# Meta keys of a pair of heads: rounded and remainder rows of the turned probabilities in one rounded product with block-diagonal values

### Which function is being tuned?

```python
SEQ = 256; META = 16; HEAD_DIM = 64; DEPTH_2 = 2
# window attention; the dense and the neighbourhood kind end the same way
p = jnp.exp(s - m)
p = (p / (jnp.sum(p, axis=-1, keepdims=True) + jnp.exp(sk - m))).astype(v.dtype)
o = (jnp.einsum('bnhgqm,bmhd->bnqhgd', p[..., :META], vm)
     + jnp.einsum('bnhgqk,bnkhd->bnqhgd', p[..., META:], vb))
```

### Which lines change?

For the meta keys of a pair, the scaled probabilities are written three times side by side (96 columns instead of 32) and turned together. VectorE copies the turned rows into a rounded tile, and overwrites rows 32 to 63 with the remainder (exact minus rounded). The values get a tile of the same 96 rows: rounded, rounded, remainder, each block-diagonal over the two heads. One rounded product of 96 rows and 128 output channels then opens the sum in PSUM and gives, for both heads, rounded x rounded, rounded values x remainder, and remainder values x rounded; the four products of the real keys follow in float32. The two float32 products of the meta keys, and the memsets of the rows that they read as zero, go. The plain meta values stay in v_tok for the queries of the meta tokens.

```diff
@@ -169,7 +169,8 @@
 M_OWN = M_SEL16 + 64
 M_TAB = M_OWN + P
 MV = 2 * META
-VS = SEQ + 3 * META
+PARTS = 3 * MV
+VS = SEQ + PARTS
 M_MA = M_TAB + 4 * L
 M_PICK = M_MA + 3 * L
 NM = M_PICK + 2 * P
@@ -225,14 +226,17 @@
         G = sb("G", [P, GATE_T, L])
         v_tok = sb("v_tok", [P, 3, 6 * P])
         S_all = sb("S_all", [P, 8 * ST])
-        PT = sb("PT", [P, 1024 + 512])
+        PT = sb("PT", [P, 1024 + 3 * P])
         att = sb("att", [P, 44])
         biasB = sb("biasB", [P, 2, 2, L])
         rstd = sb("rstd", [P, L])
         col = sb("col", [P, NC])
         mat = sb("mat", [P, NM])
         small = sb("small", [P, 256])
-        p_meta = sb("p_meta", [P, 2, 2, MV])
+        p_meta = sb("p_meta", [P, 2, 2, PARTS])
+        pt_meta = sb("pt_meta", [P, SEQ], F32R)
+        v_meta = sb("v_meta", [P, 6 * P], F32R)
+        v_part = sb("v_part", [P, P])
         router_w = sb("router_w", [P, KD, 20])
         slot_tok = sb("slot_tok", [P, BLOCKS, SEQ], F32R)
         PS = ctx.enter_context(nc.psum_tensor("PS", [P, 8, 512], F32))
@@ -261,7 +265,6 @@
         S4 = S_all[:, 0:8 * ST].rearrange("p (u b q t) -> p u b q t", u=2, b=2, q=2)
         Sm = G[:, 21, :]
         PT_b = [PT[:, 0:512], PT[:, 512:1024]]
-        PT2 = PT[:, 1024:1536]
         PTm, PTm2 = Gf[:, 22 * L:22 * L + 256], Gf[:, 22 * L + 256:22 * L + 384]
         q_meta = Gf[:, 22 * L + 384:22 * L + 512].rearrange("p (a b) -> p a b", a=2)
         minp, sump, snkp, denp = (att[:, 8 * i:8 * i + 8] for i in range(4))
@@ -1733,7 +1736,7 @@
                             vs = vstage[i % 2]
                             pe.transpose(PS[:, b, 0:P], vs[:, 0:P], ident)
                             pe.transpose(PS[:, b, P:2 * P], vs[:, P:2 * P], ident)
-                            mm = pe.transpose(PS[0:3 * META, b, 2 * P:3 * P], vs[:, 2 * P:VS], ident)
+                            mm = pe.transpose(PS[0:PARTS, b, 2 * P:3 * P], vs[:, 2 * P:VS], ident)
                         elif what == "sumC":
                             pe.wait_ge(c_squared, l * 5 + 5)
                             for e in range(5):
@@ -1793,22 +1796,21 @@
 
                         pe.wait_ge(o_lo_done, l * PAIRS + p)
                     for qt in range(2):
-                        mm = pe.transpose(PS[0:MV, 7, qt * P:(qt + 1) * P], p_meta[:, p % 2, qt, :], ident)
+                        mm = pe.transpose(PS[0:PARTS, 7, qt * P:(qt + 1) * P], p_meta[:, p % 2, qt, :], ident)
                     mm.then_inc(turned1_out, 1)
 
                 def pv(p):
 
                     typ, t, _, _ = pair_tiles(p)
                     pe.wait_ge(probsT_dve, l * (2 * PAIRS) + 2 * p + 2)
+                    vc = v_column(typ, t, 0)
+                    pe.matmul(PS[:, 7, 0:SEQ], v_meta[0:PARTS, vc:vc + P], pt_meta[0:PARTS, :], start=True, stop=False,
+                              skip_group_check=True)
                     for kt in range(2):
                         for b in range(2):
                             vc = v_column(typ, t, b)
-                            pe.matmul(PS[64 * b:64 * b + 64, 7, 0:SEQ], v_tok[:, kt, vc:vc + 64],
-                                      PT_b[b][:, kt * SEQ:(kt + 1) * SEQ], start=(kt == 0), stop=False)
-                    for b in range(2):
-                        vc = v_column(typ, t, b)
-                        mm = pe.matmul(PS[64 * b:64 * b + 64, 7, 0:SEQ], v_tok[:, 2, vc:vc + 64], PT2[:, 0:SEQ],
-                                       start=False, stop=True)
+                            mm = pe.matmul(PS[64 * b:64 * b + 64, 7, 0:SEQ], v_tok[:, kt, vc:vc + 64],
+                                           PT_b[b][:, kt * SEQ:(kt + 1) * SEQ], start=False, stop=(kt == 1), skip_group_check=True)
                     mm.then_inc(pv_out, 1)
 
                 def m_scores(m):
@@ -2307,7 +2309,6 @@
                 if c == 19:
                     mix_probs(3)
                 if c == 21:
-                    step(dve.memset(v_tok[MV:2 * MV, 2, :], 0.0))
                     pool_mix_lo()
                     o_norms(1)
                 if c == 22:
@@ -2480,11 +2481,6 @@
                     big_find()
                 if q == 0 and u >= 5 and u % 4 == 1:
                     y_rest((u - 5) // 4)
-                if q == 2 and u in (6, 7):
-                    r = MV if u == 6 else 2 * MV
-                    step(dve.memset(PT2[r:2 * r, 0:SEQ], 0.0))
-                if q == 2 and u == 9:
-                    step(dve.memset(v_tok[2 * MV:4 * MV, 2, :], 0.0))
                 if q == 2 and u == 11:
                     dve.memset(biasB[:, :, :, SEQ:L], 0.0).then_inc(setup_done, 1)
                 if u == 6 and q == 1:
@@ -2542,8 +2538,8 @@
                         dve.scalar_tensor_tensor(dst, ps, 0.125, rstd[:, 0:n], ALU.mult, ALU.mult).then_inc(out_free, 1)
                     elif kind == "v":
                         step(dve.tensor_tensor(dst, ps, rstd[:, 0:n], ALU.mult))
-                        dve.tensor_copy(vstage[i % 2][:, L:VS].rearrange("p (r k) -> p r k", r=2),
-                                        dst[:, SEQ:L].unsqueeze(1).to_broadcast([P, 2, META])).then_inc(out_free, 1)
+                        dve.tensor_copy(vstage[i % 2][:, L:VS].rearrange("p (r k) -> p r k", k=META),
+                                        dst[:, SEQ:L].unsqueeze(1).to_broadcast([P, PARTS // META - 1, META])).then_inc(out_free, 1)
                     else:
                         dve.tensor_tensor(dst, ps, rstd[:, 0:n], ALU.mult).then_inc(out_free, 1)
                     for k in ROPE_AT.get(t, []):
@@ -2565,8 +2561,12 @@
                         if what == "v":
                             step(dve.tensor_copy(v_tok[:, 0:2, i * P:(i + 1) * P],
                                                  PS[:, b, 0:2 * P].rearrange("p (k c) -> p k c", k=2)))
-                            dve.tensor_tensor(v_tok[0:3 * META, 2, i * P:(i + 1) * P], PS[0:3 * META, b, 2 * P:3 * P],
-                                              mat[0:3 * META, M_OWN:M_OWN + P], ALU.mult)\
+                            vc, low = slice(i * P, (i + 1) * P), slice(2 * MV, PARTS)
+                            step(dve.tensor_copy(v_tok[MV:MV + META, 2, vc], PS[MV:MV + META, b, 2 * P:3 * P]))
+                            step(dve.tensor_tensor(v_meta[0:PARTS, vc], PS[0:PARTS, b, 2 * P:3 * P],
+                                                   mat[0:PARTS, M_OWN:M_OWN + P], ALU.mult))
+                            step(dve.tensor_tensor(v_part[low, :], PS[low, b, 2 * P:3 * P], mat[low, M_OWN:M_OWN + P], ALU.mult))
+                            dve.tensor_tensor(v_meta[low, vc], v_part[low, :], v_meta[low, vc].bitcast(F32), ALU.subtract)\
                                .then_inc(aux_free, ax.up())
                         elif what == "sumC":
                             dve.tensor_scalar(G[:, 8, :], PS[:, b, 0:L], 1.0 / HD, EPS, ALU.mult, ALU.add)\
@@ -2657,8 +2657,12 @@
                 def turned1(p):
 
                     dve.wait_ge(turned1_out, l * PAIRS + p + 1)
+                    low = slice(MV, 2 * MV)
+                    dve.tensor_copy(pt_meta[0:PARTS, :], PS[0:PARTS, 7, 0:SEQ]).then_inc(dve_step, st.up())
                     dve.tensor_copy(PT_b[1], PS[:, 6, 0:512]).then_inc(probsT_dve, 1)
-                    dve.tensor_copy(PT2[0:MV, 0:SEQ], PS[0:MV, 7, 0:SEQ]).then_inc(probsT_dve, 1)
+                    dve.wait_ge(dve_step, st.now)
+                    dve.tensor_tensor(pt_meta[low, :], PS[low, 7, 0:SEQ], pt_meta[low, :].bitcast(F32), ALU.subtract)\
+                       .then_inc(probsT_dve, 1)
 
                 def gate_out(j):
 
@@ -2881,8 +2885,10 @@
                     for b in range(2):
                         i = 4 * (s % 2) + 2 * b
                         tile = S4[:, s % 2, b, :, 0:SEQ]
-                        pool.tensor_tensor(p_meta[:, s % 2, :, META * b:META * b + META], S4[:, s % 2, b, :, SEQ:L],
-                                           denp[:, i:i + 2].unsqueeze(2).to_broadcast([P, 2, META]), ALU.mult)
+                        parts = p_meta[:, s % 2, :, :].rearrange("p q (r k) -> p q r k", k=MV)
+                        pool.tensor_tensor(parts[:, :, :, META * b:META * b + META],
+                                           S4[:, s % 2, b, :, SEQ:L].unsqueeze(2).to_broadcast([P, 2, PARTS // MV, META]),
+                                           denp[:, i:i + 2].unsqueeze(2).unsqueeze(3).to_broadcast([P, 2, PARTS // MV, META]), ALU.mult)
                         pool.tensor_tensor(tile, tile, denp[:, i:i + 2].unsqueeze(2).to_broadcast([P, 2, SEQ]),
                                            ALU.mult).then_inc(probs_ready, 1)
                     if s < 5:
@@ -2923,9 +2929,9 @@
     p = np.arange(P)
     for t in range(3):
         c[p, M_SEL16 + 19 * t + p // 64] = 1.0
-    for b in range(2):
-        c[META * b:META * b + META, M_OWN + 64 * b:M_OWN + 64 * b + 64] = 1.0
-    c[MV:MV + META, M_OWN:M_OWN + P] = 1.0
+    for x in range(PARTS // META):
+        b = x % 2
```

(3 more changed lines are left out.)

### What does the profiler show before the change?

One profiled execution on the slowest core, in us unless ns is written; L12 is line 12 of the kernel. 1 busy time (PEld: TensorE's weight loads), 2 busy tenths in 40 slices (PEclk: granted clock), 3 DMA queues, 4 the chain that ended last, 5 costly groups with the idle time before them and its releaser, 6 DMA issues.

```text
span 1625.7 us, 33790 instructions
## 1 busy us (share of the span) xinstructions
PE 1613.0 (99%) x12606; PEld 1535.6 (94%) x12606; DVE 1185.9 (73%) x2000; ACT 910.8 (56%) x1501; POOL 315.6 (19%) x347
## 2 busy tenths in 40 slices
PE   9999999999999999999999999999999999999998
PEld 8898888899999998989999999999999898999998
DVE  7678888886655787868866657665568786887754
ACT  5567888854444566555544444444456665554543
POOL 1031222210002116424300010000103653520001
PEclk9999999999999999999999999999999999999999
DMA  8455999845555543435555555555545343565554
GB/s 290 141 186 190 334 349 368 297 151 173 175 173 177 163 154 119 142 109 165 189 174 175 173 170 181 171 177 171 179 159 176 120 156 120 180 196 189 183 184 139
DMA packets 88507, 301.59 MB, mean 186 GB/s; under 512 B 9553, under 2 KB 16721, under 8 KB 88017
## 3 DMA queue, kind: packets, MB, share of 16 engines
q1 hardware_dynamic: 84048, 295.93, 54.2%
q10 hardware_dynamic: 4352, 4.20, 0.9%
HBM read 298.74 MB, written 1.34 MB: 185 GB/s over the span
## 4 chain that ended last, share of the span: by engine, by line
PE 97%; DVE 1%; ACT 1%; DMA 0%; issue 0%; SPq 0%; DVEq 0%; ACTq 0%
PE PS L1160 25%; PE PS L1162 25%; PE PS L1161 25%; PE PS L1626 3%; PE PS L1625 3%; PE PS L1624 3%; PE PS L1806 1%; PE PS L1770 1%; PE PS L1780 1%; PE PS L1790 1%; PE PS L1810 1%; PE PS L1169 1%; PE PS L1570 0%; PE PS L1171 0%; PE PS L1170 0%; PE PS L1349 0%
## 5 line engine op out<-in xcount | busy, mean ns | idle before, releaser
L1969 DVE TENSOR_TENSOR w_lo<-raw,w_hi 128x1024 fp32r<-128x1024 f32 x486 | 611.2, 1262 | 200.1 <-ACT w_hi L614 139.7
L1160 PE MATMUL PS<-x_hi,w_hi 128*128 128x272 f32 (+1 forms) x2320 | 672.8, 290 | 3.0 <-DVE x_lo L1974 1.7
L1162 PE MATMUL PS<-x_hi,w_lo 128*128 128x272 f32 (+1 forms) x2320 | 662.8, 286 | 0.0
L1161 PE MATMUL PS<-x_lo,w_hi 128*128 128x272 f32 (+1 forms) x2320 | 660.9, 285 | 0.0
L1160 PEld LDWEIGHTS PS<-x_hi,w_hi 128*128 128x128 f32 x2320 | 437.0, 188 | 9.2 <-issue 4.5
L1161 PEld LDWEIGHTS PS<-x_lo,w_hi 128*128 128x128 f32 x2320 | 437.9, 189 | 0.3
L1162 PEld LDWEIGHTS PS<-x_hi,w_lo 128*128 128x128 f32 x2320 | 437.1, 188 | 0.0
L614 ACT ACTIVATE w_hi<-raw 128x1024 fp32r<-128x1024 f32 x326 | 339.9, 1054 | 140.5 <-PE PS L1162 124.7
L618 ACT ACTIVATE w_hi<-raw 128x1024 fp32r<-128x1024 f32 x160 | 169.8, 1061 | 224.1 <-PE PS L1162 224.1
L1160 PE MATMUL PS<-a_hi,w_hi 128*128 128x272 f32 (+1 forms) x1024 | 292.3, 285 | 0.0
L1162 PE MATMUL PS<-a_hi,w_lo 128*128 128x272 f32 (+1 forms) x1024 | 292.2, 285 | 0.0
(11 more groups left out here) (406 smaller groups left out, 1884.0 us busy)
## 6 DMA issues: line engine op xcount, KB each, us to landing
raw<-stream SPq DMA_DIRECT2D x486, 512.0 KB, 3.5
G<-stream SPq DMA_DIRECT2D x60, 512.0 KB, 5.4
biasB<-rpbz ACTq DMA_DIRECT2D x16, 256.0 KB, 3.8
G<-b1mats SPq DMA_DIRECT2D x2, 1024.0 KB, 7.3
raw<-stream SPq DMA_DIRECT2D x6, 256.0 KB, 6.0
h<-xT SPq DMA_DIRECT2D x4, 272.0 KB, 4.7
mat<-mats SPq DMA_DIRECT2D x1, 1080.0 KB, 5.0
out<-qk SPq DMA_DIRECT2D x3, 256.0 KB, 2.5
```

The source lines that it names most:

```text
L1160: pe.matmul(ps, hi, rh, start=first, stop=False)
L1161: pe.matmul(ps, hi, rl, start=False, stop=False)
L1162: return pe.matmul(ps, lo, rh, start=False, stop=last)
L1969: dve.tensor_tensor(w_lo[:, slot, :], raw_at(n) if isinstance(n, int) else raw[:, slot, :], w_hi[:, slot, :].bitcast(F32), ALU.subtract).t ...
```

### How long did it take before?

| | |
|---|---|
| time, median of 3 (lowest to highest) | 1627.16 us (1625.73 to 1628.2) |
| profiled execution, its own time | 1627.5 us |
| its span in the profile | 1625.7 us, 33790 instructions |
| granted TensorE clock, mean | 0.998 |
| TensorE matmul busy | 1613.0 us (99%) |
| VectorE busy | 1185.9 us (73%) |
| ScalarE busy | 910.8 us (56%) |
| GpSimd busy | 315.6 us (19%) |
| TensorE in the chain that ended last | 97% |

### What did the forecast say?

TensorE was taken to bound the kernel in the stretch of the pairs (busy 20.00 of 20.00 us). 1627.2 - 8.2 (pairs) + 0.5 (value tiles) = 1619.5 us, 1615.5 to 1625.0 in 8 of 10 cases.

### Faster or slower?

The kernel needs nearly the same time, 0.39% more.

| | before | after |
|---|---|---|
| time, median | 1627.3 us (6 runs, 1625.73 to 1628.2) | 1633.24 us (6 runs, 1631.93 to 1636.1) |
| ratio after / before | | 1.0039, 95% interval 1.0028 to 1.0049 |
| profiled execution: time, span | 1627.5, 1625.7 us | 1631.93, 1630.1 us |
| VectorE busy | 1185.9 us (73%) | 1215.3 us (75%) |
| TensorE in the chain that ended last | 97% | 88% |

The kernel became 0.39% slower, where 0.5% faster was forecast. From the page of the kernel after: its head and the chain that ended last. TensorE has fewer matmuls and less busy time, and VectorE, 1% of the chain before, now has 9% of it.

What follows compares the result with a forecast made beforehand.

Steps and rivals of the forecast that it cites:

- TensorE's gain in one pair: Product of probabilities and values: four meta-key records (0.46 us) go, one rounded product (0.12 us) comes; net 0.34 us a pair.
- The turning of 96 instead of 32 columns: Turning of the meta columns on TensorE: keeps two instructions of the same 128 columns, so nothing was added.
- the subtraction fits behind the turning: Behind each pair's turning on VectorE: one more subtraction, about 0.4 us plus a short drain, fits in 0.9 us.
- 8.7 us for a pair: VectorE in the pairs: with 0.45 us more in some 8.7 us a pair it stays below TensorE.
- most of it is absorbed: Value stretch: most of VectorE's added work on the value tiles is absorbed, as weight splits run three chunks ahead.
- allowance 0.5 us: Value stretch: 0.5 us added to the forecast time for VectorE's added work that is not absorbed.
- 0.8 us a value tile: VectorE at each value tile: three more operations, at most 0.28 us each, with drains about 0.8 us.
- 5 us asked where 2.6 us are idle: VectorE in the value stretch, busy 8.72 of 10.00 us: six tiles in a row ask some 5 us, 2.6 idle.
- all on the chain that sets the end: Pairs on TensorE: 0.34 us a pair, times 24, gives 8.2 us, all shortening the chain that sets the end.
- The strongest way to the other side: VectorE without reserve in value stretch and behind turnings: twelve tiles at 0.8 us cost 9.6 us, end 1629 us; slower 0.06.

### Why was the prediction wrong?

**The main cause.** The kernel became 0.39% slower since the change gives VectorE three more small operations for each of the six value tiles of a layer, in a stretch where it had almost no time left: between the first value tile and the operand that TensorE asked for first it was idle for 2.6 of 22.7 us in the first layer and 1.9 of 22.5 us in the second, and the change adds over 7 us in each. Added alone to the kernel before, this value side cost 10.6 us (1637.4 against 1626.8 us). Taken out of the change, with the new product kept, the kernel took 1622.8 us, 0.23% faster than before. The exchange of products is a gain of 4 us; the preparation of its operands loses more.

**What was right: TensorE's gain in one pair.** The forecast took away four float32 records of 0.115 us and added one rounded product of 0.12 us, 0.34 us a pair. From the gate's last product to the first instruction behind the pair's product it went from 1.66 to 1.35 us, 0.31 us; undisturbed pairs come every 8.95 us instead of 9.26 us. The turning of 96 instead of 32 columns cost TensorE nothing that shows: two products in 0.38 us both times.

**Right in most pairs: the subtraction fits behind the turning.** In the pair looked at it ended at 624.74 us and TensorE asked at 625.14 us. In the last pair of each layer it did not fit, and TensorE came to the value products 0.4 us later than without it. Its other cost is indirect, see below. (The forecast had 8.7 us for a pair; before the change most took 9.25 to 10.3 us.)

**The step that failed: "most of it is absorbed", allowance 0.5 us.** It has two faults.

First, the size. The forecast had 0.8 us a value tile, three operations of 0.28 us. From the tile's copy to the next split of weights it took 0.66 us before and 1.7 to 2.0 us after, so 1.0 to 1.3 us were added, over 7 us a layer. One part is that operations which depend on each other, or which the code makes wait for each other, run end to end: in the old form the split of weights started 0.21 us after the start of the 0.28 us masking, and now each of the last four takes its full length and 0.02 to 0.04 us more. The other part goes with GpSimd. The last subtraction, whose two operands both lie in SBUF, took 0.28 us in the second and fifth tile of the first layer, where GpSimd was idle, and 0.51 to 0.52 us in the other four, where it began in the middle of a rotation on GpSimd (565.66 to 566.43 us for the one that began at 566.06). The two masking operations just ahead of it, of the same or more partitions and with one operand in PSUM, took 0.29 us under the same rotation. The traces show this in every tile of both layers; no run took GpSimd's work away. The Trainium skill, page "SBUF — State Buffer", section "SBUF: two separate sides", has it that VectorE with two SBUF inputs and GpSimd hold a port pair one at a time; by that rule the trace agrees, with 0.52 against 0.28 us.

Second, the reserve. The forecast itself had 5 us asked where 2.6 us are idle, and trusted the weight splits, which run three chunks ahead, to absorb the difference. It took them for what TensorE would ask of VectorE first. It was another: the small product that spreads the reciprocal roots of branch C (the dense attention), three chunks behind the last value tile's turning, whose operand VectorE makes in program order behind all the value work. Before, that operand was ready at 588.6 us and the product ran at 590.5 us: a margin of 1.95 us. From the first value tile to the start of the operation that makes the operand it took 22.7 us before and 27.8 us after, 5.0 us more, so the margin was gone and TensorE stood for 2.7 us, in each of the two layers. With this product asked for one chunk later, and no operation less, the kernel took 1627.9 us instead of 1633.2 us. The value stretches were then still 2.0 and 2.5 us longer than before. 1.0 us of this in each layer is a new wait at the first scores, which the move itself may have made; most of the rest are waits for value tiles (0.4 us in the first and 0.7 us in the second layer) and for a weight split (0.3 us in each), which show VectorE late at other places too.

**The clock, which the forecast left out.** In the first layer's value stretch TensorE ran at the full rate (2.4 GHz) until it stood for 2.7 us at this product. 1.3 us after it began again its products came every 0.23 us instead of 0.12 us for over 3 us, and the granted clock of the stretch from 590 to 600 us was 0.83: the lower level is 1.2 GHz. The price can be read in the second layer: of two kernels with the same wait there, the change had a full clock behind it and the kernel before with only the value side added had a fallen one (0.66 in the stretch from 1255 to 1260 us). They took 42.5 and 44.2 us for the stretch, 1.7 us. The change's own runs spread from 1631.9 to 1636.1 us, and their mean clock goes down in the same order, from 0.997 to 0.994; the runs before spread over 2.5 us only. One fall of this length stands in the first block of both profiled executions too, near 30 us before and near 75 us after, so only the later ones go with the change. The Trainium skill, page "TensorE: Matmul & The Clock Gate", section "What's actually happening", describes a gate that sets the rate by how busy the array has been recently. The trace agrees in three of the four pauses of 2.7 us that these two kernels have, with a half rate behind them; behind the fourth the rate stayed full.

**The second term that came out smaller: 8.2 us, "all on the chain that sets the end".** The 24 pairs at 0.31 us would give 7.4 us; the kernel without the added value operations gained 4.0 us, and without the subtraction behind each turning as well 5.7 us. Two things took the rest.

The subtraction is one. Besides the last pair of each layer, it makes VectorE come later to the remainders of the next scores, and these then fall under GpSimd's scaling of the probabilities and its rotation. In one pair of the first layer the two remainders took 2.16 us with the subtraction and 0.99 us without it, and TensorE then stood for 1.3 us instead of 0.2 us. First with, then without it (VectorE's timelines):

```profile
638.72 2.16 DVE L2524 TENSOR_TENSOR a_lo<-qk,a_hi 128x272 fp32r<-128x272 f32 x2
```

```profile
639.26 0.99 DVE L2524 TENSOR_TENSOR a_lo<-qk,a_hi 128x272 fp32r<-128x272 f32 x2
```

In sum the subtraction costs 2.7 us by the timelines and 1.8 us by the two times.

The other is the next pair of the first layer, around the meta queries of the neighbourhood attention, which has no reserve. From the first score to that of pair 5 it took 48.15 us before and 48.19 us without the added value operations and the subtraction, although TensorE had less to do in each of these pairs: it stood for 1.0 us at the remainders of the scores, and what four pairs had gained was gone. Timeline of the kernel before at this place: TensorE starts its scores 0.15 us after VectorE's remainders are done (650.37 plus 2.78).

```profile
650.37 2.78 DVE L2527 TENSOR_TENSOR a_lo<-qk,a_hi 128x272 fp32r<-128x272 f32 x2
...
653.30 0.39 PE L1770 MATMUL PS<-a_hi 64*128 64x272 f32 x1
```

With both additions taken out the same two took 3.71 us. One of these operations takes 0.44 us in the median and 2.82 us at this place, where GpSimd works without a break from 649.27 to 652.34 us. First VectorE there and the line of all 36 (shortest, median and longest in ns), then GpSimd:

```profile
649.82 3.71 DVE L2524 TENSOR_TENSOR a_lo<-qk,a_hi 128x272 fp32r<-128x272 f32 x2
...
L2524 DVE TENSOR_TENSOR a_lo<-qk,a_hi x36: 410/435/2818, 599.6 to 1353.1; 128x256 fp32r<-128x256 f32 x24, 128x272 fp32r<-128x272 f32 x12
```

```profile
649.27 1.03 POOL L2886 TENSOR_TENSOR S_all<-S_all,att 128x512 f32<-128x512 f32 x1
...
650.58 1.03 POOL L2886 TENSOR_TENSOR S_all<-S_all,att 128x512 f32<-128x512 f32 x1
651.58 0.76 POOL L2862 TENSOR_TENSOR G<-G,mat 128x272 f32<-128x272 f32 x1
```

So what TensorE waits for in this pair is VectorE, and VectorE's work is stretched beside GpSimd's. At other places it is GpSimd that gives way: in the kernel before, two of these subtractions at 1311.7 us keep 0.41 us each, and the scaling beside them takes 2.9 instead of 1.03 us. This is read from the traces; no run moved GpSimd's work. Nor was it tried whether the smaller DMA scratch or the other places of the tiles in memory matter; the sums leave under 1 us for them.

**The strongest way to the other side** was named (VectorE has no reserve in the value stretch, 1629 us) but was given 6% only, and priced without the clock and with too short operations: 9.6 us was foreseen for it, 10.6 us measured. That the two are near is partly luck: over 14 us of work were added to VectorE and some of it was absorbed, and each fall of the clock added 1.7 us. Its time of 1629 us was still 4 us too low, as it kept the full 8.2 us of gain.

### What carries over to other kernels?

Before work is moved to an engine that is some 90% busy in a stretch, find the first thing that the bounding engine asks of it behind the added work, in program order, and measure that margin; a deep buffer on another path says nothing of it. Price small operations that wait for each other by the distance from start to start in such a chain, and with GpSimd at work if it is, not by the mean length of a lone one. Where the bounding engine has no idle time at all, look for a place where it starts within some 0.2 us of another engine's end: a saving made ahead of such a place is given back there. Then look at what makes that other engine late: here it was a third one, GpSimd, that lengthened VectorE's work.

### What did the runs show of the hardware?

- A pause of TensorE of 2.7 us was followed by a half clock in three of four cases in two profiled executions; in the second layer, where it fell in one and not in the other, it cost 1.7 us on top of the pause.
- A 32x128 subtraction on VectorE with two operands in SBUF takes 0.28 us alone and 0.51 to 0.52 us when it starts in the middle of a GpSimd operation on SBUF; with one operand in PSUM 0.29 us either way.
- A subtraction of 128x256 or 128x272 on VectorE with two operands in SBUF took 0.41 to 0.44 us with GpSimd idle, and up to 2.82 us while GpSimd ran one operation on SBUF after the other: it can lose more time than a single GpSimd operation lasts. Where the subtraction kept its 0.41 us beside GpSimd, the GpSimd operation grew instead, from 1.03 to 2.9 us.
- A rounded product of 96 rows and 256 columns, in between rounded and float32 ones, adds 0.12 us ahead of it and 0.22 us behind it by the distances of starts (625.02, 625.14, 625.36 us); a step from a rounded to a float32 product was 0.21 us before too (620.95 to 621.16 us).
